# A chunk stage on 64x64 blocks, an early gate weight and an end by halves, in a fused RWKV-7, GLA and mixture-of-experts block

## What was changed

**Chunk stage.** `MT`, `X_`, `XT_` and `Y_` hold only the 64x64 diagonal blocks, the two chunks of a tile on the two halves of the partitions. Every product on them becomes products of 64x64 blocks, each in one of the four quarters of PE: input rows 0 to 63 or 64 to 127, output columns likewise. `XT_` is made by transposing `X_` from the start (`x_turned`, in the loop over units), not by a mask on DVE and a second add on POOL. `mv` becomes `values()` inside level 0; gate products move into level 1, GLA pieces into levels 1 to 4. Increments and transitions go in pairs on the two row halves. The two token groups of `AY` are transposed by quarter products with the identity.

**Loads.** `MT` now lies in slots 2 and 3, so W1 chunk 0 of expert 0 is loaded before the chunk stage is over. `p` and `w_ple` get memory that the experts leave alone (`AY`, `T34`) and are loaded behind `gathered`, in front of the stream, no longer behind it. `w_ple_gate` and the final norm's weight are loaded where they were.

**End.** `p` is transposed inside expert 30, two of the four `w_ple` products follow it, the other two stand around the last scatter. Expert 31 starts with chunk 0. The gates of the last expert are turned earlier and in another bank. The last gate products are two of 256 columns, the last norm works on halves, the square root's table is loaded ahead, and the last half is scaled by ACT and DVE together and stored by two queues. ACT's and DVE's loops over experts end two experts early, and these stand written out.

```
+            load_w1(0, 0, 0)
             sp.wait_ge(rkk_ok, 1)
...
-            sp.wait_ge(reff_ps, 1)
-            load_w1(0, 0, 0)
-            sp.wait_ge(h_ps, 3)
+            sp.wait_ge(reff_ps, 2)
             load_w1(0, 0, 1)
...
+            sp.wait_ge(gathered, 1)
+            sp.dma_start(PX, p.rearrange("a b (t q) n -> q (a b t) n", q=P)).then_inc(brow_in, 16)
+            sp.dma_start(PLW, w_ple[0].rearrange("(k q) n -> q k n", q=P)).then_inc(brow_in, 16)
+
             def stream(nb):
...
+                quarters = [(c, j, HALF[j], slice(P * t + 64 * c, P * t + 64 * (c + 1)), slice(64 * c, 64 * (c + 1)))
+                            for c in range(2) for j in range(2)]
+                for c, j, rj, tok, ch in quarters:
+                    mm(bank(b[j])[HALF[c], 0:128], hp3(BF)[rj, h, tok], AR5[rj, h, t, :, ch])
+                for c, j, rj, tok, ch in quarters:
+                    mm(bank(b[j])[HALF[c], 128:256], hp3(KF)[rj, h, tok], AR5[rj, h, t, :, ch])
+                for c, j, rj, tok, ch in quarters:
+                    ins = mm(bank(b[j])[HALF[c], 256:320], AR5[rj, h, t, 0, ch], hp3(BF)[rj, h, tok])
                 ins.then_inc(mat_ps, 1)
+            def x_turned(n):
+                u = MAT_ORDER[n]
+                pe.wait_ge(x1_ok, n + 1)
+                pe.transpose(bank(6 + u // 4)[:, P * (u % 4):P * (u % 4 + 1)], X_[:, 2 * u:2 * u + 2, :].rearrange("p m w -> p (m w)"),
+                             ID[:, :]).then_inc(x1t_ps, 1)
...
             for n, u in enumerate(MAT_ORDER):
                 mats(n, u)
                 gg_part(n)
+                if n >= 2:
+                    x_turned(n - 2)
...
+            def below(lv, s):
+                if lv:
+                    pe.wait_ge(x1t_ok, 2 + 2 * (lv - 1) + s + 1)
+                for u in range(HP):
+                    for j in range(2):
+                        for c in range(2):
+                            m = 8 * s + 2 * u + j
+                            ins = mm(bank(2 * s + c)[HALF[j], 64 * u:64 * (u + 1)], MT[HALF[c], m, 0:64], X_[HALF[c], m, :])
+                ins.then_inc(y_ps, 1)
+            def step(lv, s):
+                pe.wait_ge(y_ok, 2 * lv + s + 1)
+                pe.wait_ge(x1t_ok, 2)
+                for u in range(HP):
+                    for c in range(2):
+                        for j in range(2):
+                            ins = mm(bank(2 * s + j)[HALF[c], 64 * u:64 * (u + 1)], XT_[HALF[j], 4 * s + u, c, :], Y_[HALF[j], 4 * s + u, c, :])
+                ins.then_inc(xx_ps, 1)
+            def turn(lv, s):
+                pe.wait_ge(xx_ok, 2 * lv + s + 1)
+                for u in range(HP):
+                    m = 8 * s + 2 * u
+                    ins = pe.transpose(bank(2 * s)[:, P * u:P * (u + 1)], X_[:, m:m + 2, :].rearrange("p m w -> p (m w)"), ID[:, :])
+                ins.then_inc(xx_ps, 1)
...
             for lv in range(5):
+                below(lv, 0)
+                below(lv, 1)
+                if lv == 0:
+                    values()
+                if lv == 1:
+                    gate_product(0)
+                    gate_product(1)
+                if lv == 2:
+                    pe.wait_ge(gate_ok, 2)
                     gla_added(0)
+                if lv >= 3:
+                    gla_state(lv - 2)
+                step(lv, 0)
+                step(lv, 1)
...
+                turn(lv, 0)
+                turn(lv, 1)
...
+            pe.wait_ge(sg_ok, 3)
+            pe.wait_ge(wu_ok, 1)
+            added((0, 1))
             pe.wait_ge(wu_ok, 4)
+            transitions()
+            out_intra()
             state(1)
+            read_out()
             pe.wait_ge(reff_ok, 2)
+            out_state(1)
+            added((2,))
             state(2)
             out_state(2)
             out_state(3).then_inc(o_ps, 1)
...
+                if ple:
+                    pe.wait_ge(pt_ok, 1)
+                    pe.wait_ge(xg_ok, i + 2)
+                    ple_product(0, 0)
+                    pe.wait_ge(ys_ok, i + 2)
+                    ple_product(1, 0)
...
-                            w1_stage(i + 1, h + odd, 1 - odd)
+                            w1_stage(i + 1, h + odd, 1 - odd, 0 if last else START)
...
+                ple_product(0, 1)
                 pe.wait_ge(ys_ok, NE * nb + 1)
                 for t in range(TT):
                     for half in range(2):
+                        s = slice(64 * half, 64 * half + 64)
+                        ins = mm(bank(2 * t + half), OHGT[s, P * t:P * (t + 1)], YS[s, :], False, True, True)
+                    ins.then_inc(acc_done, 1)
+                ple_product(1, 1)
```

More of the change, by code:

```diff
@@ L767, in _ @@
+            act.wait_ge(rs_ok, 4)
+            act.activation(SM[:, 19:20], SM[:, 17:18], ACT.Sqrt, bias=SM[:, 115:116], scale=1.0 / D).then_inc(rstd_sq, 1)
+            act.wait_ge(rs_ok, 5)
+            link(act.activation(RES[:, 1, 0:512], XN[:, 0:512], ACT.Copy, scale=SM[:, 29:30]))
+            act.dma_start(out[0, P:T, 0:512], RES[:, 1, 0:512]).then_inc(out_done, 16)
         @block.vector
@@ new lines, in _, with added @@
+            rb = (4, 6)
+            stb = (2, 3)
+            def added(cs):
+                for h in range(HP):
+                    for first in (True, False):
+                        for c in cs:
+                            t, r = c // 2, HALF[c % 2]
+                            tok = slice(512 * t + P * h, 512 * t + P * (h + 1))
+                            lhs, rhs = (Bt[r, tok], U0[r, t, P * h:P * (h + 1)]) if first else (Kt[r, tok], Vt[r, tok])
+                            ins = mm(bank(hb[c])[:, P * h:P * (h + 1)], lhs, rhs, first, not first)
+                            if h == HP - 1 and not first:
+                                ins.then_inc(h_ps, 1)
@@ L1623, in _, with ple_product, w1_stage @@
             ins.then_inc(gtt_ps, 1)
-            def w1_stage(i, h, odd):
+            def ple_product(t, half):
+                for k in range(2):
+                    ins = mm(bank(6 + t), PT[:, k, P * t:P * (t + 1)], PLW[:, k, 512 * half:512 * (half + 1)], k == 0, k == 1)
+                ins.then_inc(pw_ps, 1)
+            def w1_stage(i, h, odd, start=START):
                 pe.wait_ge(xg_ok, i + 1)
@@ L1642, in w1_stage, with turn_back, w2_stage @@
                         ins.then_inc(w1_used, 1)
-            def w2_stage(i, h, odd, last=False):
-                if not last:
+            def turn_back(i, b):
+                pe.wait_ge(ohg_ok, i + 1)
+                for t in range(TT):
+                    ins = pe.transpose(bank(b)[:, P * t:P * (t + 1)], OHG3[:, t, :], ID[:, :])
+                ins.then_inc(ohgt_ps, 1)
+            def w2_stage(i, h, odd, last=False, ple=False):
+                if last:
+                    pe.wait_ge(pt_ok, 3)
+                    turn_back(i, 6)
+                else:
                     pe.wait_ge(oh_ok, i + 2)
@@ L1687, in pair @@
                         ends = last and odd and b == nb - 1
-                        w2_stage(i, h, odd, ends)
+                        w2_stage(i, h, odd, ends, last and not odd and b == nb - 1)
                         if ends:
```

511 lines of the change are left out of this document (248 added, 263 removed).

## Baseline

| | before |
|---|---|
| median of three runs | 1221.19 us |
| the profiled execution's own time | 1220.24 us |
| its span, first to last instruction | 1218.4 us |
| mean granted TensorE clock | 0.986 of full |
| PE busy | 1154.8 us, 95% |
| DVE, ACT, POOL busy | 343.8, 221.6, 51.6 us |
| DMA | 432.02 MB, 355 GB/s over the span |

### Profiler output for the unedited kernel

One profiled execution on the slowest core, in us unless ns is written; L12 is line 12 of the kernel. 1 busy time (PEld: TensorE's weight loads), 2 busy tenths in 40 slices (PEclk: granted clock), 3 DMA queues, 4 the chain that ended last, 5 costly groups with the idle time before them and its releaser, 6 DMA issues.

```text
span 1218.4 us, 14658 instructions
## 1 busy us (share of the span) xinstructions
PE 1154.8 (95%) x5623; PEld 539.2 (44%) x5623; DVE 343.8 (28%) x755; ACT 221.6 (18%) x400; POOL 51.6 (4%) x97
## 2 busy tenths in 40 slices
PE   8999999999999999999999999999999999999996
PEld 6877898543333333333333333333333333333342
DVE  2365655432232222222222222223222222222122
ACT  3233211121111111111111111111111211111123
POOL 7005400000000000000000000000000000000000
PEclk9999999999999999999999999999999999999999
DMA  9500206979999999999999999999999999999960
GB/s 327 182 1 1 61 1 244 345 293 429 428 429 428 427 429 429 429 428 428 429 429 429 428 428 429 429 429 428 428 429 429 429 427 429 429 429 428 427 266 36
DMA packets 41829, 432.02 MB, mean 355 GB/s; under 512 B 5284, under 2 KB 8680, under 8 KB 16680
## 3 DMA queue, kind: packets, MB, share of 16 engines
q1 hardware_dynamic: 41696, 431.60, 84.8%
q10 hardware_dynamic: 104, 0.03, 0.0%
HBM read 430.57 MB, written 1.05 MB: 354 GB/s over the span
## 4 chain that ended last, share of the span: by engine, by line
PE 59%; DMA 38%; DVE 1%; issue 1%; ACT 0%; SPq 0%; ACTq 0%; DVEq 0%
PE ps L1184 55%; DMA ring<-in_w_dram 31%; DMA ka<-in_w_dram 7%; PE ps L1653 1%; PE ps L1421 1%; PE ps L1606 1%; DMA ay<-in_norm_ple_dram 0%; PE ps L1663 0%; PE ps L1211 0%; ACTq L535 0%; SPq L311 0%; PE ps L1295 0%; PE ps L1524 0%; PE ps L1540 0%; SPq L308 0%
## 5 line engine op out<-in xcount | busy, mean ns | idle before, releaser
L1184 PE MATMUL ps<-ring,ay 128*64 128x512 f32 x1024 | 243.5, 619 | 34.7 <-DMA ring<-in_w_dram 33.5
L1184 PE MATMUL ps<-ring,gqk 128*64 128x512 f32 x1024 | 226.0, 599 | 6.1 <-DMA ring<-in_w_dram 5.2
L1117 DVE COPY t<-ps 128x512 f32<-128x512 f32 x32 | 22.1, 692 | 515.1 <-PE ps L1184 515.1
L1184 PEld LDWEIGHTS ps<-ring,ay 128*64 128x64 f32 x1024 | 72.7, 141 | 180.3 <-issue 134.7
L1184 PEld LDWEIGHTS ps<-ring,gqk 128*64 128x64 f32 x1024 | 78.6, 139 | 150.5 <-issue 142.5
L1184 PE MATMUL ps<-ring,bu 128*128 128x512 f32 (+1 forms) x224 | 86.1, 537 | 1.1 <-DVE bu L778 1.0
L718 ACT ACTIVATE t<-ps 128x512 f32<-128x512 f32 x32 | 19.1, 597 | 359.8 <-PE ps L1184 359.8
L1184 PE MATMUL ps<-bu,ring 128*128 128x256 f32 (+2 forms) x328 | 69.2, 373 | 1.3 <-DVE bu L789 1.2
L1184 PE MATMUL ps<-yb,ohgt 64*128 64x512 f32 x264 | 65.6, 615 | 0.1
L1184 PEld LDWEIGHTS ps<-bu,ring 128*128 128x128 f32 (+1 forms) x328 | 60.0, 190 | 11.0 <-ACT omka L553 1.4
L1184 PE MATMUL ps<-lg,gqk 128*64 128x512 f32 x256 | 58.0, 593 | 4.1 <-DMA ka<-in_w_dram 4.1
(11 more groups left out here) (332 smaller groups left out, 895.6 us busy)
## 6 DMA issues: line engine op xcount, KB each, us to landing
ring<-in_w_dram SPq DMA_DIRECT2D x128, 2048.0 KB, 24.4
lg<-in_w_dram SPq DMA_DIRECT2D x16, 2048.0 KB, 26.0
bkv<-in_w_dram SPq DMA_DIRECT2D x16, 2048.0 KB, 31.3
ka<-in_w_dram SPq DMA_DIRECT2D x16, 2048.0 KB, 27.8
bu<-in_w_dram SPq DMA_DIRECT2D x16, 2048.0 KB, 28.7
ring<-in_w_in_dram SPq DMA_DIRECT2D x5, 2048.0 KB, 18.5
ring<-in_w_out_dram SPq DMA_DIRECT2D x1, 4096.0 KB, 12.9
ring<-in_w_ple_gate_dram SPq DMA_DIRECT2D x1, 4096.0 KB, 32.4
```

The lines of the kernel that those rows point to most:

```text
L1117: dve.tensor_copy(HS[:, 512:1024].rearrange("p (j q) -> p j q", j=4), bank(5).rearrange("p (q j) -> p j q", j=4)).then_inc(hs1, 1)
L1184: return pe.matmul(out_, lhs, rhs, start=start, stop=stop, skip_group_check=shared)
```

## Forecast, written ahead of the run

PE in the chunk stage was taken as the bound, setting when the fixed-length expert weight stream starts. 1220.24 less 23.4 and 5.1 gave 1191.7; with 0.95 for the median 1192.7, said as 1193; range 1182 to 1210.

## Measured

New time over old: 0.9747, so faster.

| | before | after |
|---|---|---|
| median of the runs beside each other | 1221.48 us (4 runs, 1220.29 to 1226.88) | 1191.12 us (4 runs, 1189.47 to 1196.72) |
| ratio, 95% interval | | 0.9747, 0.971 to 0.9783 |
| the profiled execution's own time, its span | 1220.24, 1218.4 us | 1189.66, 1187.9 us |
| PE, DVE, ACT, POOL busy | 1154.8, 343.8, 221.6, 51.6 us | 1121.3, 322.1, 217.9, 45.7 us |

A forecast was written before the change was run, and what follows sets the result against it.

The forecast's parts named there:

- rival B: Quarter products: all four quarters really at once, 0.028 us each, a level 4.1 us instead of 5.1, end 1185; 17%.
- forecast A: Quarter products: price near 0.06 us each, a level 5.1 us, end 1186 to 1200; 60%.
- step 2: Levels to the last WU copy: sum 40.4 us, w_out load at 174.8 instead of 193.89, -19.
- step 3: States, from the last WU product to PE's last read: ends at 194.5 instead of 217.9, -23.4 in all by then.
- step 4: The end: -2.2 us up to the last gate product, -2.9 from the last sigmoid on, together -5.1.
- four-strip row: Profile row of 8 products on four 32-wide column strips, 0.057 us each; taken as nearest for the 0.06 price.
- Step 1: Token groups and unit loop: wait for POOL eats the units' saving; levels start at 134.4 instead of 135.34.
- The cover: Before the first reissue: loads of p and w_ple (3.1 us) fit into 5 us of DMA standstill; uncovered they cost 3.1.
- C: Quarter products: only two quarters at once, 0.112 us each, +26.6 us, end 1219, no change; 10%.
- E: Quarter products cost 0.226 us like 64-column products with long weights: +85, unit loop +13, end 1291; 5%.
- D: Each change of PE's tiling mode costs about 0.16 us, some 30 more changes, +5 us, end 1198; 8%.

The follow-up runs named there:

- the row orders: Changed kernel with only the order of quarter products changed in `below`, `step` and WU; one execution took 1194.27 us.
- the full end: Changed kernel with the end put back: last gate product over 512 columns, norm and scaling over whole rows, one store; ratio 0.9763 to the kernel before.
- the last one: Changed kernel with late group-norm rows, x reload and W1 chunk 0 (behind the b1 load), and half the inner output product behind the read-out product; median 1184.44 us.
- quiet levels: Changed kernel with group-norm rows, the reload of x and W1 chunk 0 loaded behind the w_out load; median 1188.76 us, ratio 0.9726 to the kernel before.
- the repeat: The changed kernel run once more without edits, as yardstick; ratio 0.9773 to the kernel before.
- filled gap: Changed kernel with one more product on PE in the 1.04 us gap before the bonus products; ratio 0.9771 to the kernel before.

## Review

### Why the prediction was right, step by step

The mechanism was right: the reissue moved by 25.5 us and the end by as much, plus the tail. Sizes were not: in the levels rival B came true, not the forecast A. By stretch, each end read from PE's or SyncE's rows:

| stretch | predicted | measured |
|---|---|---|
| token groups (99.97 before, 97.88 after) to first level | -0.9 | -0.5 |
| first level to w_out load (step 2) | -18.1 | -21.8 |
| w_out load to output transposes (step 3) | -4.3 | -2.4 |
| to the first reissue | 0 | +1.3 |
| to expert 30 on PE | 0 | +0.6 |
| to the end of the last gate product (step 4) | -2.2 | -3.1 |
| to the end of the span (step 4) | -2.9 | -2.5 |
| sum | -28.5 | -28.4 |

The spans differ by 30.5: the 2.1 that are left lie ahead of the token groups, where nothing that bounds PE was changed. Some 1.3 to 1.6 of them are chance: the profile of before has half clock from 12 to 16 us, that of after none, and three kernels of this study that have it too (the row orders, the full end, the last one) start the token groups at 99.2 to 99.5 instead of 97.88.

**Price of a quarter product: the step that failed.** I took 0.06 from the four-strip row; in rotation it is 0.034, near rival B's 0.028. On the 352 quarter products of the levels and values that is 352 x 0.026 = 9.2 us, so step 2 should have come to 31.2 us instead of 40.4. It came to 36.7. The quiet levels show 3.5 of that as standstill and low clock (w_out 33.3 behind the first level). The other 2.1 are not waiting: PE's idle times there, for copies of ACT and DVE (0.25 in the row of level 2 above), add up to 2.4, and the forecast had 2.0 and 0.7 for the last copy. They lie in busy time: eight transposes last 1.04 to 1.38 where it had 0.87, which is 1.3 in five levels, and from the first WU product to w_out are 3.8 (162.16 to 165.97) where it had 3.4; the rest isn't traced.

The price was wrong only for the 384 products in rotation. The 128 others cost what was forecast: WU's 0.060, the inner output's 0.061 (64 from 171.50 to 175.38) and the token groups' 0.063, the last two with two quarters in turn:

```profile
99.72 2.08 PE L1209 MATMUL ps<-id,ka 64*64 64x64 f32 x64
101.73 1.09 PE L1333 MATMUL ps<-id,bu 128*128 128x128 f32 x8
```

So B had the price, and its level too where nothing disturbs it. Its 4.1 counts a level without the pieces that are worked in between. Without these (10.1 us) the five levels of the quiet run (132.71 to 162.16) come to 3.9 each; those of the profile after (132.78 to 165.71, pieces 10.8) to 4.4, standstill and low clock included. A had 5.1. B's 1185 was missed by the losses named below, which no rival had. The last version, without the standstill and with the read-out wait filled, has a median of 1184.44, though it also loads in another order.

**States.** Predicted 19.7, measured 21.6, and 18.4 in the repeat (170.97 to 189.41), where the clock stayed at 1.00. The forecast held within 1.3; the low clock was not in it. (The terms of step 3 add up to 194.3, not 194.5.)

**Step 1.** POOL's wait is there, 0.97 us long instead of 3, because PE arrives late itself: at the first units its clock is 0.60, which the forecast had not.

**Buffers.** The cover was right (2.96 measured without it), but 1.3 us are lost at its edge, which I had put at nothing. **End.** Both terms are within 0.9 us.

**Rivals.** C and E are out by the price. The reading against D, 0.485 against 0.48 in a unit, compared two groups that both have a change of shape in front. Without a change 32 whole products of that shape take 0.435 each:

```profile
35.86 14.08 PE L1209 MATMUL ps<-bu,ring 128*128 128x256 f32 x64
49.78 1.89 PE L1209 MATMUL ps<-bu,t 128*128 128x256 f32 x8
```

Four behind the quarter products of a unit take 1.83 (120.02 to 121.85), 0.09 more than 4 x 0.435. So D's 0.16 a change is too much, though that a change costs nothing isn't shown; of the drain that the Trainium skill states ("TensorEngine Tiling (Array Packing)", Key Properties) at most these 0.09 us show here. Of the rule in the Trainium skill, "TensorE: Matmul & The Clock Gate", Part 3, that a weight load overlaps only in another row group, the orders show no trace: alternating columns cost what alternating rows do.

So a price too high by 10 us (with the read-out's 32) stood against losses that no term held: the standstill and the low clock behind it (3.5), the low clock behind the read-out wait (3.2), and 1.9 at the reissue and behind it. The sum was right partly by luck.

### What to carry to other kernels

When products become short, price them by a row with the same rotation over quarters, and count anew what their length had hidden: copies between engines, and the arrival of the engine's own code. Keep bulk loads away from a stretch of many short instructions, and where loads are moved, ask which small one now stands behind them: here the place of 0.25 MB of biases decided whether the first reissue came at 244.00 or 238.63, with 8 us won on PE ahead of both.

### What the runs showed of the hardware

- PE's code comes by DMA in packets of 16 KB. In levels made of quarter products one is due about every 5 us (before the change 13 to 18), and beside a burst of 3.9 MB (130 to 143 us) it came 3.1 us late: 1.6 to 2.2 us of standstill in level 1 in each of the ten profiles with that burst or with 1.8 MB of it, none there in the three without. In the read-out product, beside w_out and the loads behind it, two of the 13 profiles have another of 1.0 us (quiet levels, filled gap), and seven a shorter one. The Trainium skill, "Runtime: NRT & Kernel Launch", Instruction fetch mechanics, says that code is refilled in blocks of 16 KiB and that this is mostly hidden; the packets agree, the standstill doesn't.
- The granted clock fell to half (1.2 GHz) right behind that standstill in nine of those ten profiles, and in none of the three without it; behind the read-out wait in six of ten, and in none of the three where it was filled. A third fall, near 106 us, outlived the filling of the gap ahead of it; a fourth, between 201 and 215 us in seven of the 13 profiles, no run looked into. So removing waits went with fewer falls, but what the chip looks at isn't shown.
